# First layer's seams: the second mean square taken from sums of x², x·p and p², and the first chunk handed over in quarters

## The diff under test

The second mean square of a seam is no longer taken from the new x. With p the weighted y and r the reciprocal root of y's mean square, the new x is x + r·p, so its sum of squares is that of x, plus 2r times that of x·p, plus r² times that of p². The first is known earlier: for seam 0 it is spread from values that the first norm had computed, by one more matmul in block 4 and an ACT copy; for seam 1 it is the mean square that seam 0 left. The squares of y, x·p and p² are formed for a chunk as soon as its y is there, behind the following block (`weigh`, one on ACT and one on DVE, which wait for each other), and added over slots by DVE; only the last chunk is left for the seam (`weigh_last`). The roots read PSUM directly, with scale and bias in the ACT instruction (also at the later seams and joins). The new x of one chunk is formed only when that chunk is normalised, and chunk 0 is handed to PE tile by tile (`first_x`, `first_hi`, `first_lo`). In seam 0 the low part takes the shift itself. The last down block is narrow and is added to `y` straight from PSUM (`add_sums`). The split of the fourth unit of the next block moves into the seam, on ACT behind the first root, on DVE ahead of the last chunk. The loops over MLP parts are unrolled where this needs it.

```diff
 PE, seam
+                    q = y_qs[s.n]
+                    pe.wait_ge(y_red, 8 * s.n + 4)
+                    for which in range(3):
+                        pe.matmul(ps[which][:, 0:TOK], ones, q[:, which, 0, :], start=True, stop=False)
+                    pe.wait_ge(y_red, 8 * s.n + 6)
+                    pe.matmul(ps[0][:, 0:TOK], ones, q[:, 0, CH, :], start=False, stop=True).then_inc(y_sum, 1)
+                    pe.wait_ge(yp_sq, NCK * (s.n + 1))
+                    for k in range(CH):
+                        pe.matmul(ps[2][:, 0:TOK], ones, q[:, 2, CH + k, :], start=False, stop=(k == CH - 1))
+                    pe.wait_ge(y_red, 8 * s.n + 8)
+                    pe.matmul(ps[1][:, 0:TOK], ones, q[:, 1, CH, :], start=False, stop=True).then_inc(x_sum, 1)
+                    return
...
 ACT
+            def weigh(n, c):
+                q = y_qs[n]
+                act.wait_ge(y_red, 8 * n + max(c - 1, 0))
+                at = CH if c else 0
...
+                act.activation(q[:, 0, at:at + CH, :], y[:, CH * c:CH * (c + 1), :], ACT.Square).then_inc(y_sq, 1)
+                act.wait_ge(y_post, NCK * n + c + 1)
+                act.activation(q[:, 2, at:at + CH, :], tmp[:, 0] if c == NCK - 1 else y[:, CH * c:CH * (c + 1), :], ACT.Square).then_inc(yp_sq, 1)
+            def mean_root(src, to, done):
+                act.activation(rs[:, to, :], src, ACT.Sqrt, bias=eps_col, scale=1.0 / D).then_inc(done, 1)
+            def seam(s, left=()):
+                    weigh(s.n, NCK - 1)
+                    act.wait_ge(y_sum, s.n + 1)
+                    mean_root(ps[0][:, 0:TOK], 0, y_root)
+                    for grp in left:
+                        split(grp, slots=(SLOTS - 1,))
+                    act.wait_ge(x_ms, s.n + 1)
+                    act.activation(rs[:, 1, :], conv_tmp[:, 0, :], ACT.Sqrt).then_inc(x_root, 1)
...
 DVE
+            def weigh(n, c):
+                q, post = y_qs[n], SEAMS[n].post
+                dve.wait_ge(y_sq, NCK * n + c + 1)
+                for k in range(CH * c, CH * (c + 1)):
+                    ins = dve.tensor_scalar(y[:, k, :], y[:, k, :], post(k), None, MUL)
+                ins.then_inc(y_post, 1)
...
+                dve.tensor_tensor(q[:, 1, at:at + CH, :], xr[:, chunk(c), :], y[:, chunk(c), :], MUL).then_inc(xy_done, 1)
+                dve.wait_ge(xy_done, NCK * n + c + 1)
+                dve.wait_ge(yp_sq, NCK * n + c + 1)
+                if c:
+                    dve.tensor_tensor(q[:, :, 0:CH, :], q[:, :, 0:CH, :], q[:, :, CH:2 * CH, :], ADD).then_inc(y_red, 1)
+                if c == NCK - 2:
+                    for have, upto in ((2, 3), (1, 4)):
+                        dve.wait_ge(y_red, 8 * n + upto - 1)
+                        dve.tensor_tensor(q[:, :, 0:have, :], q[:, :, 0:have, :], q[:, :, have:2 * have, :], ADD).then_inc(y_red, 1)
+            def weigh_last(n):
...
+                    ins = dve.tensor_scalar(tmp[:, 0, k, :], y[:, CH * c + k, :], post(CH * c + k), None, MUL)
+                ins.then_inc(y_post, 1)
+                dve.wait_ge(y_sq, NCK * (n + 1))
+                halve_twice(n, 0, 8 * n + 6)
+                dve.wait_ge(y_post, NCK * (n + 1))
+                dve.tensor_tensor(q[:, 1, CH:2 * CH, :], xr[:, chunk(c), :], tmp[:, 0], MUL).then_inc(xy_done, 1)
+                dve.wait_ge(y_root, n + 1)
+                dve.reciprocal(rs[:, 0, :], rs[:, 0, :]).then_inc(y_rs, 1)
+                dve.wait_ge(xy_done, NCK * (n + 1))
+                halve_twice(n, 1, 8 * n + 8)
...
+                if s.post:
+                    weigh_last(n)
+                    dve.wait_ge(y_rs, n + 1)
+                    normed_y(0)
+                    dve.wait_ge(x_sum, n + 1)
+                    r, t, m = rs[:, 0, :], rs[:, 1, :], conv_tmp[:, 0, :]
+                    x_step(dve.scalar_tensor_tensor(t, ps[2][:, 0:TOK], 1.0 / D, r, MUL, MUL))
+                    x_step(dve.scalar_tensor_tensor(t, ps[1][:, 0:TOK], 2.0 / D, t, MUL, ADD))
+                    x_step(dve.tensor_tensor(t, t, r, MUL))
+                    x_step(dve.tensor_tensor(m, m, t, ADD))
+                    dve.tensor_scalar(m, m, EPS, None, ALU.max).then_inc(x_ms, 1)
+                    new_x(0)
+                root_to_rstd(n + 1)
...
+                normed_x(0)
+                low_part(0)
+                normed_y(1)
+                for c in range(1, NCK):
+                    new_x(c)
+                    if c == NCK - 1:
+                        split(left, (SLOTS - 1,))
+                    dve.wait_ge(x_new, NCK * n + c + 1)
+                    normed_x(c)
+                    if c < NCK - 1:
+                        normed_y(c + 1)
+                    low_part(c)
...
 DVE, end of the first stage
-            split(7)
+            split(7, (0, 1))
+            weigh(0, 0)
+            split(7, (2,))
+            weigh(0, 1)
+            split(7, (3,))
             dve.wait_ge(y_added, 4)
             fold(28, 0, tmp[:, 0])
-            split(8, (0,))
-            reduce_y(0)
-            split(8, (1, 2))
+            weigh(0, 2)
+            split(8, (0, 1, 2))
             dve.wait_ge(folded, 8)
             dve.tensor_tensor(y[:, chunk(3), :], tmp[:, 0], tmp[:, 1], MUL).then_inc(y_added, 1)
-            split(8, (3,))
...
 DVE, end of the second stage
+            down(MLP_PARTS - 1, 0, 0)
             for c in range(NCK - 1):
+                last = 8 * MLP_PARTS + G - 2 + c
+                weigh(1, c)
+                if c < NCK - 2:
+                    split(last)
+                    down(MLP_PARTS - 1, (c + 1) // 2, (c + 1) % 2, ())
+            split(8 * MLP_PARTS + G, (0, 1))
+            split(8 * MLP_PARTS + G, (2,))
+            add_sums(AB_IN[0], AB_IN[1] - 1, 1, y[:, chunk(NCK - 1), :])
+            dve.wait_ge(folded, AB_IN[1])
+            seam(SEAMS[1], 8 * MLP_PARTS + G)
```

More of the change, by code:

```diff
@@ L29 @@
 HALF = TOK // 2 + 1
+CH = 4
+NCK = KT // CH
 EPS = 1e-6
@@ L450, in GEMM_PE, with block_ @@
         def GEMM_PE(pe):
-            def block_(u, blk, half, operand, ready=None, units=4, slot0=0, between=None, after=1, order=None, narrow=False):
+            def block_(u, blk, half, operand, ready=None, units=4, slot0=0, between=None, after=1, order=None, narrow=False, piece=None):
                 if not isinstance(blk, int):
@@ L462, in block_ @@
                     for q in range(UK):
+                        if piece is not None and k == 0:
+                            piece(q)
                         for n in range(NT):
@@ L486, in seam @@
                 if s.post:
[L487 to L499, removed]
+                    q = y_qs[s.n]
[10 more added lines that the diff above has]
+                    return
+                pe.wait_ge(tail_red, s.n // 2)
+                pe.matmul(ps[1][:, 0:TOK], ones, conv_tmp[:, 0, :], start=True, stop=False)
+                pe.wait_ge(x_sq, NCK * (s.n - 2) + NCK)
+                for k in range(CH * (NCK - 1), KT):
+                    ins = pe.matmul(ps[1][:, 0:TOK], ones, s.sq[:, k, :], start=False, stop=(k == KT - 1))
                 ins.then_inc(x_sum, 1)
@@ L639, in transpose_x_rows, with spread_mean_square @@
                 ins.then_inc(x_rows_tr, 1)
+            def spread_mean_square():
+                pe.wait_ge(folded, 4)
+                pe.wait_ge(coef_ready, 3)
+                pe.matmul(ps[7][:, 0:TOK], ones[0:64, :], rs[0:64, 1, :], start=True, stop=True).then_inc(ms0_sum, 1)
             def z_from(k):
@@ L726, in seam @@
                 if s.to_xin:
                     for c in range(NCK):
[L728 to L734 removed]
+                        if c:
+                            act.wait_ge(xn_ready, s.xn + c)
@@ L736, in join_raw @@
+                        if c:
+                            if not s.shift:
+                                ins = act.activation(xin[:, CH * c:CH * (c + 1), 0:TOK], hf[:, CH * c:CH * (c + 1), :], ACT.Copy)
+                            ins.then_inc(xin_hi, 1)
             def join_raw(n, grp, blk):
@@ L804, in GEMM_ACT @@
                     act.activation(tmp[:, 1], tmp[:, 1], ACT.Sigmoid).then_inc(gate_act, 1)
-            for c in range(NCK - 1):
-                square_y(0, c)
-            split(8, slots=(1, 2))
+            weigh(0, NCK - 2)
+            split(8, slots=(0, 1, 2))
             act.wait_ge(pe_unit, 32)
@@ L811, in GEMM_ACT @@
             act.activation(tmp[:, 1], sums[1], ACT.Sigmoid).then_inc(folded, 1)
-            split(8, slots=(3,))
-            seam(SEAMS[0])
+            seam(SEAMS[0], (8,))
             G = MLP[0] // 4
@@ new lines, in halve_twice @@
+            def halve_twice(n, which, upto):
+                q = y_qs[n]
+                for have in (2, 1):
+                    dve.tensor_tensor(q[:, which, CH:CH + have, :], q[:, which, CH:CH + have, :], q[:, which, CH + have:CH + 2 * have, :], ADD).then_inc(y_red, 1)
+                    if have > 1:
+                        dve.wait_ge(y_red, upto - 1)
+            def weigh_last(n):
```

(4 more changed lines are left out.)

235 lines of the change are left out of this document (142 added, 93 removed).

## What the kernel has to compute

```python
def rmsnorm(x, g):
    y = xf * lax.rsqrt(jnp.mean(xf * xf, axis=-1, keepdims=True) + NORM_EPS)
    return y * g
...
x_lat = x_lat + gt1 * rmsnorm(y_lat, norm_mix_post)
h_lat = modulate(rmsnorm(x_lat, norm_mlp_pre), sh2, sc2)
x_lat = x_lat + gt2 * rmsnorm(sq_relu_mlp(h_lat, w_mlp_in, w_mlp_out), norm_mlp_post)
...
h = rms_norm(x, mix_norm_g[layer])
z = h @ ab_w_in[i]
```

## The kernel as it stood

| | us |
|---|---|
| runs | 3374.75, 3380.45, 3397.26 |
| their median | 3380.45 |
| the profiled execution: its own time | 3383.86 |
| its span (first to last instruction) | 3382.1 |
| PE busy in the span | 3178.9 (94%) |
| DVE busy | 2120.8 (63%) |
| ACT busy | 1437.3 (42%) |
| mean granted PE clock | 0.965 of full speed |

### Its profile

The page is one execution under the profiler, slowest core; times in us unless marked ns, Lnnn a source line. Parts: engine busy times, 40 slices in busy tenths (PEclk is TensorE's granted clock), DMA queues, the critical chain, the costliest instruction groups (busy, mean ns, idle before and its releaser), DMA issues.

```text
span 3382.1 us, 53983 instructions
## 1 busy us (share of the span) xinstructions
PE 3178.9 (94%) x22409; PEld 2765.4 (82%) x22409; DVE 2120.8 (63%) x1834; ACT 1437.3 (42%) x1559; POOL 325.0 (10%) x227
## 2 busy tenths in 40 slices
PE   5788789899999999799799999999989999999998
PEld 3445568778888888699698888888989888888888
DVE  7658755665655656759666655665655665566564
ACT  4446634343333333367344434433334443443333
POOL 2978720000000000000000000000000000000000
PEclk7878999999999999899899999999999999999999
DMA  9998985445555555355255555555534555556552
GB/s 294 291 299 241 266 276 178 158 139 193 190 186 186 194 190 186 124 174 180 79 171 199 196 189 187 187 193 190 186 119 150 199 197 188 182 179 206 191 186 87
DMA packets 351036, 643.32 MB, mean 190 GB/s; under 512 B 21599, under 2 KB 50359, under 8 KB 350519
## 3 DMA queue, kind: packets, MB, share of 16 engines
q1 hardware_dynamic: 309952, 561.42, 50.9%
q10 hardware_dynamic: 40951, 79.98, 7.2%
HBM read 637.29 MB, written 4.06 MB: 190 GB/s over the span
## 4 chain that ended last, share of the span: by engine, by line
PE 87%; DMA 4%; DVE 3%; ACT 2%; POOL 1%; SPq 1%; issue 1%; ACTq 0%; DVEq 0%; POOLq 0%
PE acc L471 43%; PE acc L472 27%; PE acc L468 5%; PE acc L469 5%; DMA raw<-in_w_mod_dram 3%; PE acc L1387 1%; ACT u L1641 1%; PE acc L1479 1%; DMA r_scratch<-rw 1%; POOL cpow L2040 1%; DMA tw<-r_scratch 1%; PE acc L1462 1%; PE acc L583 0%; PE acc L1446 0%; POOL ptmp L2040 0%
## 5 line engine op out<-in xcount | busy, mean ns | idle before, releaser
L922 DVE TENSOR_TENSOR w_lo<-raw,w_hi 128x2048 fp32r<-128x2048 f32 x484 | 1105.8, 2291 | 944.7 <-ACT w_hi L704 943.1
L704 ACT ACTIVATE w_hi<-raw 128x2048 fp32r<-128x2048 f32 x484 | 924.3, 1915 | 1152.3 <-PE acc L472 1152.0
L471 PE MATMUL acc<-hid,w_hi 128*128 128x512 f32 x3840 | 1332.1, 392 | 0.0
L472 PE MATMUL acc<-xin,w_lo 128*128 128x256 f32 x3968 | 1112.7, 280 | 0.0
L472 PE MATMUL acc<-hid,w_lo 128*128 128x256 f32 x3840 | 1073.3, 280 | 0.0
L471 PE MATMUL acc<-xin,w_hi 128*128 128x512 f32 x2496 | 870.6, 393 | 8.8 <-DVE xin L947 8.8
L471 PEld LDWEIGHTS acc<-hid,w_hi 128*128 128x128 f32 x3840 | 720.8, 188 | 158.9
L472 PEld LDWEIGHTS acc<-xin,w_lo 128*128 128x128 f32 x3968 | 748.8, 189 | 0.0
L472 PEld LDWEIGHTS acc<-hid,w_lo 128*128 128x128 f32 x3840 | 721.0, 188 | 0.1
L471 PEld LDWEIGHTS acc<-xin,w_hi 128*128 128x128 f32 x2496 | 470.9, 189 | 113.3 <-issue 9.2
L468 PE MATMUL acc<-xin,w_hi 128*128 128x256 f32 x1472 | 413.9, 281 | 8.4 <-DVE xin L947 8.4
(11 more groups left out here) (280 smaller groups left out, 2123.5 us busy)
## 6 DMA issues: line engine op xcount, KB each, us to landing
raw<-in_ffn_w_gate_dram SPq DMA_DIRECT2D x88, 1024.0 KB, 5.2
raw<-in_ffn_w_up_dram SPq DMA_DIRECT2D x88, 1024.0 KB, 5.2
raw<-in_ffn_w_down_dram SPq DMA_DIRECT2D x88, 1024.0 KB, 5.0
raw<-in_w_mod_dram ACTq DMA_DIRECT2D x76, 1024.0 KB, 10.2
raw<-in_w_mlp_in_dram SPq DMA_DIRECT2D x64, 1024.0 KB, 5.3
raw<-in_w_mlp_out_dram SPq DMA_DIRECT2D x64, 1024.0 KB, 5.0
raw<-in_s_w_glu_dram SPq DMA_DIRECT2D x32, 1024.0 KB, 5.3
raw<-in_ab_w_in_dram SPq DMA_DIRECT2D x32, 1024.0 KB, 5.3
```

Source lines behind the costliest of these rows:

```text
L471: pe.matmul(bank, w_hi[:, slot, w], operand[:, kt, :], start=first, stop=False)
L472: ins = pe.matmul(bank[:, 0:TOK], w_lo[:, slot, w], operand[:, kt, 0:TOK], start=False, stop=last)
L704: act.activation(w_hi[:, slot, :], raw[:, slot, :, :].rearrange("p k n -> p (k n)"), ACT.Copy).then_inc(hi_ready, 1)
L922: dve.tensor_tensor(w_lo[:, slot, :], raw[:, slot, :, :].rearrange("p k n -> p (k n)"), w_hi[:, slot, :].bitcast(F32), SUB).then_inc(lo_re ...
```

## A guess before measuring

TensorE carries 87% of the chain of waits and is cut off about 33 us in each of two seams. Terms 8.85 + 13.15 + 0.85 - 0.55 = 22.3 us; 3383.86 becomes 3361.6, less 3.4 to the median: 3358, range 3343 to 3373.

## Timing with the edit

The kernel now needs 0.63% less time.

Ten executions of the changed kernel have a median of 3357.23 us (3350.30 to 3360.30), ten of the kernel before 3376.21 (3374.54 to 3397.26). The ratio is 0.9937, 95% interval 0.9922 to 0.9953: 21.3 us at that ratio, 16 to 26 by the interval, and 19.0 between the medians. The forecast was 22.3 us and 3358. Later, in another series, five executions stood at 0.9927 (0.9912 to 0.9942) of the kernel before. The forecast time hit partly by luck: it was counted from 3380.45, the median of three runs, which ten runs put 4.2 lower, and the gain fell 1.0 to 3.3 short of 22.3.

A forecast was written before the change was run, and what follows sets the result against it.

The forecast's parts named there:

- Both seams: First layer's two seams: TensorE restarts earlier, remaining chunks interleave with its first block; gains 8.85 and 13.15 us.
- the wait for chunk 3: First block after each seam: TensorE waits for VectorE's last chunk, 2.85 us in the first seam, 0.9 in the second.
- VectorE's lateness: Entry to the seams: work moved behind the blocks makes the y product 2.0 us late, the second seam's addition 1.75.
- The seam itself: From the end of the y product or addition to TensorE's restart: 16.05 us in the first seam, 15.9 in the second.
- I let it end at 24.65: First block after the first seam: TensorE's first unit takes 8.6 us as before, ending 24.65 after the y product.
- rival 1: First seam: POOL's clearing holds DVE, chunk 3 comes 3.5 us later; gain 18.8, or 15.8 with a clock fall; chance 0.22.
- The wait of 0.75 for chunk 2: First block after the first seam: TensorE, its first unit ended at 24.65, waits 0.75 us for chunk 2.
- The spread matmul: Block 4: one more small sum for the first x's mean square costs at most 0.6 us, 0.55 taken as lost.
- The later seams: Two later seams: the root reads PSUM directly, saving DVE's 0.42 us with its hand-over, 0.85 in all.
- Rival 2: Both seams: chunk 2's additions run without waits, seams start on time, chunks come as wanted; gain 30.5, 3350 us; chance 0.15.
- Rival 3: First block after each seam: clock stays at 0.50 throughout; 5.3 us slower than before, 3386; chance 0.06.
- Rival 4: Both seams: the second sum still waits for its own chain, only the quarters help; gain 3, 3377 us; chance 0.04.

The follow-up runs named there:

- sums_pe: Changed kernel with VectorE's last two additions dropped, TensorE summing twelve tiles instead of three; last weight matmul to first block's end 46.9 and 42.4 us, against 49.8 and 44.2.
- pool_split: Changed kernel with GpSimd instead of VectorE splitting slot 3 in both seams; last weight matmul to first block's end 50.5 and 47.7 us, against 49.8 and 44.2.
- late_sum: Changed kernel with the second mean square taken from the new x again; last weight matmul to first block's end 51.4 and 50.9 us, against 49.8 and 44.2.
- whole_chunk: Changed kernel with TensorE waiting for all four low pieces of chunk 0; last weight matmul to first block's end 48.1 and 44.0 us, against 49.8 and 44.2.

## Review

### Why the prediction was right, step by step

- *Both seams.* Gains forecast 8.85 and 13.15, measured 8.7 and 13.6. The mechanism of the forecast holds: the early start, the interleaving, the wait for chunk 3 in the first seam (2.85 forecast, 2.56 measured) and in the second (0.9 and 0.9).
- *VectorE's lateness* was right in kind and too large in the first seam: the y product began 1.1 later relative to TensorE's last block, not 2.0, a sum of small things: four products with a column scalar took 1.14 and not 1.4 each time, and neighbours overlapped by 0.1. The additions cost what their rows said (3.36 and 2.75 for 3.4 and 1.8 + 0.95). In the second seam the addition started 1.7 after TensorE's end (1386.45 and 1384.72), as forecast within 0.2. sums_pe shows that this lateness is paid in full: without it the stretches are 1.2 (from 48.1) and 1.8 shorter.
- *The seam itself*: 15.3 from the end of the y product or addition to the restart in both (650.74 to 666.07), 16.05 and 15.9 forecast.
- *The terms that were mis-sized* are the first and the last unit of the first block behind the first seam. "I let it end at 24.65", 8.6 after its start, as before: it took 7.1, since the clock stayed at 0.50 for 2.8 us and not 6.2 (690.7 less 684.54). So TensorE waited already for chunk 1 (1.5), which the forecast did not have; as chunk 3 sets the end, this error cost nothing. The last unit does count: it was taken at 5.85 and took 7.5, with the fall of the clock that the forecast knew only as an addition to rival 1. That its +1.6 does not show in the gain is luck: chunk 3 came 1.4 sooner after TensorE's last block than forecast, 0.9 by the smaller lateness and 0.5 from the end of the y product on (38.6 for 39.15). The wait of 0.75 for chunk 2 is a slip of the sum: its own terms (30.75 less 24.65 and 5.55) give 0.55; measured were 0.48.
- *The spread matmul* cost 0.82, in every one of the 13 profiles that have it, against 0.55 taken and "at most 0.6".
- *The later seams* can't be read off: from the third seam to the Fourier blocks' end the 13 profiles took 152.7 to 155.5, the kernel before 155.8; the 0.85 forecast is smaller than that spread.
- *Rival 1, the clearing holds VectorE*: fell, 2.29 for the split beside it. The rows on multiplications on which it rested hold for operations with inputs, as pool_split shows. *Rival 2, the cover holds*: fell, VectorE runs without a gap into both seams. *Rival 3, the clock stays low through the block*: fell, 2.8 us at 0.50 and a short relapse. *Rival 4, no effect of the sums*: fell by late_sum, but with a remark: the formula carries 8.2 (10.0) of 22.7 (24.4), the edits around it the larger part.

### What to carry to other kernels

Where one engine feeds another in pieces, the last piece's arrival is the price: handing the first one over sooner, reordering the feeder's work or raising the consumer's clock at the start moved the end by 1 us at most here, the fall of the clock apart; taking 2.75 us of work from the feeder moved it by 1.2 and 1.8. So give the feeder's work to whoever waits (here sums to TensorE), and measure each seam from block end to block end, because elsewhere in this program one stage that no run touched differed by 3.4 us between two executions of the same kernel. A sum that algebra gives before its operands are there was here worth most for the overlap that it permits.

### What the runs showed of the hardware that was not expected

- GpSimd's subtraction of two SBUF tensors (4.80 us) stopped VectorE's two-input additions for some 4.2 us (5.26 for 1.09); its clearing of 4096 columns did not touch a two-input subtraction (2.29 for 2.29).
- TensorE's granted clock fell to 0.50 behind a wait of only 2.56 us, for 3.4 us, in two profiles of the same kernel, and stayed at 1.00 behind a wait of 2.54 in another kernel (whole_chunk). What decides between the two stays open.
